# Delta rule with both token halves side by side, each with its own buffers and PSUM banks

**Trace summary.** How to read it: one execution, slowest core, us unless ns; L and a number is a source line. 1 busy time by engine, 2 the same in 40 slices (tenths; PEclk the granted TensorE clock), 3 DMA queues, 4 the chain that set the end, 5 groups by cost and what they waited for, 6 DMA issues and landing times.

```text
span 3147.4 us, 36813 instructions
## 1 busy us (share of the span) xinstructions
PE 2893.7 (92%) x13542; PEld 2439.9 (78%) x13542; DVE 1831.5 (58%) x2032; ACT 1307.4 (42%) x1523; POOL 172.5 (5%) x129
## 2 busy tenths in 40 slices
PE   7996767999898899999999969989797999999997
PEld 7995646878787788888888859868686888888885
DVE  6776532776674755554555557784467444444444
ACT  4444211344443455543444343433444434344442
POOL 0001311000000000000000000560000000000000
PEclk9998867999999999999999989997898999999998
DMA  8992000778582655555555539864074555555552
GB/s 288 296 324 101 1 0 0 268 244 283 197 302 98 236 176 185 173 187 188 187 186 187 187 114 323 276 227 147 1 241 148 187 187 187 187 187 187 187 186 95
DMA packets 291578, 579.26 MB, mean 184 GB/s; under 512 B 9040, under 2 KB 46064, under 8 KB 289936
## 3 DMA queue, kind: packets, MB, share of 16 engines
q1 hardware_dynamic: 289920, 565.03, 53.6%
q0 software_dynamic: 1552, 12.76, 1.1%
HBM read 575.66 MB, written 2.10 MB: 184 GB/s over the span
## 4 chain that ended last, share of the span: by engine, by line
PE 86%; DVE 8%; ACT 3%; issue 2%; POOL 1%; DMA 1%; DVEq 0%; SPq 0%; ACTq 0%; POOLq 0%
PE GP L772 25%; PE GP L774 25%; PE GP L773 25%; PE TA L748 2%; PE TB L431 1%; PE TB L748 1%; DVE wlo L1404 1%; DVE ada_acc L1392 1%; PE TA L1036 1%; PE GP L417 1%; ACT whi L1107 1%; PE TB L959 1%; PE TB L958 1%; PE TA L934 1%; PE TA L926 1%
## 5 line engine op out<-in xcount | busy, mean ns | idle before, releaser
L1404 DVE TENSOR_TENSOR wlo<-raw,whi 128x1024 fp32r<-128x1024 f32 (+2 forms) x904 | 1082.4, 1214 | 826.5 <-ACT whi L1107 814.4
L1107 ACT CAST whi<-raw 128x1024 fp32r<-128x1024 f32 (+2 forms) x904 | 922.3, 1030 | 1228.8 <-PE GP L774 1193.7
L772 PE MATMUL GP<-whi,hhi 128*128 128x512 f32 (+2 forms) x2752 | 1065.8, 387 | 24.3 <-DVE wlo L1404 18.5
L773 PE MATMUL GP<-wlo,hhi 128*128 128x512 f32 (+2 forms) x2752 | 1057.3, 384 | 0.0
L774 PE MATMUL GP<-whi,hlo 128*128 128x512 f32 (+2 forms) x2752 | 1057.3, 384 | 0.0
L772 PEld LDWEIGHTS GP<-whi,hhi 128*128 128x128 f32 x2752 | 520.5, 189 | 117.9 <-DVE wlo L1404 20.5
L774 PEld LDWEIGHTS GP<-whi,hlo 128*128 128x128 f32 x2752 | 519.8, 189 | 89.8
L773 PEld LDWEIGHTS GP<-wlo,hhi 128*128 128x128 f32 x2752 | 520.4, 189 | 88.0 <-issue 1.0
L1392 DVE SCALAR_TENSOR_TENSOR ada_acc<-raw,csig,ada_acc 128x512 f32<-128x512 f32 x360 | 284.5, 790 | 10.2
L772 PE MATMUL GP<-whi,f2hi 128*128 128x512 f32 x512 | 204.4, 399 | 0.0
L774 PE MATMUL GP<-whi,f2lo 128*128 128x512 f32 x512 | 202.5, 395 | 0.0
(11 more groups left out here) (311 smaller groups left out, 1978.8 us busy)
## 6 DMA issues: line engine op xcount, KB each, us to landing
raw<-in_w_up SPq DMA_DIRECT2D x108, 1024.0 KB, 5.3
raw<-in_w_down SPq DMA_DIRECT2D x108, 1024.0 KB, 5.1
raw<-in_w_ada SPq DMA_DIRECT2D x96, 1024.0 KB, 5.1
raw<-in_w_gate SPq DMA_DIRECT2D x44, 1024.0 KB, 5.2
raw<-in_w_in SPq DMA_DIRECT2D x48, 856.0 KB, 6.1
raw<-in_w_xkv SPq DMA_DIRECT2D x32, 1024.0 KB, 5.4
raw<-in_w_in SPq DMA_DIRECT2D x24, 1024.0 KB, 5.1
raw<-in_w_in SPq DMA_DIRECT2D x24, 864.0 KB, 4.9
```

Of the source, the lines that this page charges most:

```text
L772: pe.matmul(o, ahi[:, kt, t], whi[r][:, k, 0:q.width], start=first, stop=False)
L773: pe.matmul(o, ahi[:, kt, t], wlo[r][:, k, 0:q.width], start=False, stop=False)
L1107: nc.scalar.copy(whi[(2 * g + s) % NRING][:, :, 0:q.width], raw[j % NSLOT][:, 2 * s:2 * s + 2, 0:q.width])\
L1404: TTo(wlo[r][:, :, 0:q.width], raw[j % NSLOT][:, 2 * s:2 * s + 2, 0:q.width], whi[r][:, :, 0:q.width].bitcast(F32), ALU.subtract).then_inc ...
```

**Timings so far.**

| | us |
|---|---|
| time, median of 3 (lowest to highest) | 3149.22 (3146.02 to 3149.51) |
| the profiled execution, its own time | 3149.17 |
| span of its profile | 3147.4 |
| TensorE busy (share of the span) | 2893.7 (92%) |
| VectorE busy | 1831.5 (58%) |
| ScalarE busy | 1307.4 (42%) |
| GpSimd busy | 172.5 (5%) |
| mean granted TensorE clock, share of full speed | 0.943 |

**Reference program.**

```python
p = h @ w_in                       # u (pooled rows), q, k, v, z, two logits a head
qkv = silu(causal_dwconv(q, k, v));  q, k = l2_normalize(q) * Dh ** -0.5, l2_normalize(k)
gc = cumsum(g in the chunk);  decay = exp(where(causal, gc_i - gc_j, -inf))
l_mat = where(strict, beta * (k @ k.T) * decay, 0)
u_c, w_c = solve((I + l_mat), [v * beta, k * beta * exp(gc)])
attn = (q @ k.T) * decay;  q_dec = q * exp(gc);  k_dec = k * exp(gc_last - gc)
for each chunk:                    # 4 chunks of 64 tokens, in order
    v_new = u_i - w_i @ state
    o_i = qd_i @ state + attn_i @ v_new
    state = state * dec_i + kd_i.T @ v_new
o = rms_norm(o, norm_g) * silu(z)
x = x + concatenate([y_pool, o]) @ w_mix_out
```

**Patch.** Each half gets a set of temporaries (`DN[0]`, `DN[1]`) and a pair of PSUM banks (`AB[0]` is `TA`, `TB`; `AB[1]` is the four banks of `GP`). The room for the first set is that of the split weights (`ring`), so the first two units of `mix_out` are no longer split at the end of `w_in` (`ahead=False`) but near the end of the scan. Preparation, the levels and the products behind them run step by step for both halves in turn. The scan still takes the four chunks in order, but in two groups of four heads; the state alternates between two buffers, GpSimd writes the decayed state, the update of the state is issued before the output products, and chunk 0, whose state is zero, does without the products with it. The product with the mask `strict` is gone from VectorE (the level masks cut the same rows). Norm, gate and turn of the output are moved: the first half's are done in the scan, and the turns of both (`dn_turn`) come after the first two units of `mix_out`, which read only the pooled rows. VectorE and ScalarE follow the order of the TensorE code shown.

```diff
-        whi = [fixed(f"whi{i}", [P, 2, 512], F32R) for i in range(NRING)]
-        wlo = [fixed(f"wlo{i}", [P, 2, 512], F32R) for i in range(NRING)]
+        ring0 = (nc.sbuf_base + 31) // 32 * 32
+        ring = fixed("ring", [P, 2 * NRING, 1024])
+        whi = [nc.alloc_sbuf_tensor_at(f"whi{i}", [P, 2, 512], F32R, offset=ring0 + 4096 * i) for i in range(NRING)]
+        wlo = [nc.alloc_sbuf_tensor_at(f"wlo{i}", [P, 2, 512], F32R, offset=ring0 + 4096 * (NRING + i)) for i in range(NRING)]
...
-        ST, SQ = tmp[10], tmp[11]
+        rings = [ring[:, i, :].rearrange("p (a b) -> p a b", b=P) for i in range(2 * NRING)]
+        flat8 = flat[:, :].rearrange("p (a b) -> p a b", b=P)
+
+        def hd(hf, j):
+            return p1[:, hf, POOL_W + 1024 * j:POOL_W + 1024 * j + 1024].rearrange("p (a b) -> p a b", b=P)
+
+        SW = [p1[:, h, 0:1024].rearrange("p (a b) -> p a b", b=P) for h in range(2)]
+        keys = ("KB", "KBT", "KT", "QT", "DT", "LT", "YY", "TT", "MT", "AA", "SQ")
+        late = [ar(f"t{i}", [P, 8, P])[:, :, :] for i in range(8)]
...
@@ -684,28 +692,60 @@
                 g.tensor_tensor(cb, cb, csg[:, :, :], ALU.mult).then_inc(S("cv_m"), 1)
 
 
...
+            def joined(hf, e, level):
+                a = slice(4 * e, 4 * e + 4)
+                g.tensor_tensor(DN[hf]["MT"][:, a, :], DN[hf]["LT"][:, a, :], rows(level, 4), ALU.mult).then_inc(S("lv_m"), 1)
+
+            for hf in range(NH):
                 g.wait_ge(S("dn_lt"), hf + 1)
                 for e in range(2):
-                    joined(e, C("levels", 0, P))
-                g.wait_ge(S("dn_at_mm"), hf + 1)
-                g.tensor_tensor(k3, k3, cols(ex[:, 8:16], P), ALU.mult)
-                g.tensor_tensor(v3, v3, cols(beta[:, hf * 8:hf * 8 + 8], P), ALU.mult)
-                g.tensor_tensor(KB[:, :, :], KB[:, :, :], cols(ex[:, 0:8], P), ALU.mult).then_inc(S("dn_mul"), 1)
-                for lv in range(1, 6):
+                    joined(hf, e, C("levels", 0, P))
+            for lv in range(1, 6):
+                for hf in range(NH):
                     for e in range(2):
 
-                        g.wait_ge(*((S(f"lv_u{e}"), 6 * hf + 1) if lv == 1 else (S(f"lv_y{e}"), 5 * hf + lv - 1)))
-                        joined(e, C("levels", lv * P, P))
+                        g.wait_ge(*((S("lv_u"), 2 * hf + e + 1) if lv == 1 else (S("lv_y"), 4 * (lv - 2) + 2 * hf + e + 1)))
+                        joined(hf, e, C("levels", lv * P, P))
+                if 2 <= lv <= 3:
+                    hf = lv - 2
+                    v3, KB = hd(hf, 2), DN[hf]["KB"]
+                    g.tensor_tensor(v3, v3, cols(beta[:, hf * 8:hf * 8 + 8], P), ALU.mult)
+                    g.tensor_tensor(KB, KB, cols(ex[hf][:, 0:8], P), ALU.mult).then_inc(S("dn_mul"), 1)
+                if lv == 4:
+                    for hf in range(NH):
+                        k3 = hd(hf, 1)
+                        g.tensor_tensor(k3, k3, cols(ex[hf][:, 8:16], P), ALU.mult).then_inc(S("dn_kd"), 1)
...
+            def decayed(n):
+                old, new = SW[(n + 1) % 2], SW[n % 2]
+                hf, c = divmod(n, 2)
+                for e in range(2):
+                    a = slice(4 * e, 4 * e + 4)
+                    g.wait_ge(S(f"sc_u{e}"), n)
+                    if n >= 2:
+                        g.wait_ge(S("sc_o"), n)
+                    g.tensor_tensor(new[:, a, :], old[:, a, :], cols(ex[hf][:, 16 + 8 * c + 4 * e:20 + 8 * c + 4 * e], P), ALU.mult)\
+                        .then_inc(S(f"sc_d{e}"), 1)
+
...
+            AB = [halves(hf) for hf in range(NH)]
+            pe.wait_ge(S("gp_g"), 1)
+            pe.wait_ge(S("cv_e"), 6)
+            for hf in range(NH):
                 for j, m_ in enumerate(("upto", "after", "chunk0", "chunk1")):
-                    m = pe.matmul(TA[:, 8 * j:8 * j + 8], C(m_), gd, start=True, stop=True)
+                    m = pe.matmul(AB[hf][0][:, 0, 8 * j:8 * j + 8], C(m_), gdec[:, hf * 8:hf * 8 + 8], start=True, stop=True)
                 m.then_inc(S("dn_sum"), 1)
...
+                KB, B8 = DN[hf]["KB"], AB[hf][1]
                 pe.wait_ge(S("dn_tg"), hf + 1)
                 for b in range(2):
...
                 m.then_inc(S("dn_diff"), 1)
...
                 pe.wait_ge(S("dn_kb"), hf + 1)
                 for h in range(8):
...
                 pe.wait_ge(S("dn_dm"), hf + 1)
                 for h in range(8):
-                    m = turn(B8[:, h, :], KB[:, h, :])
+                    m = turn(AB[hf][1][:, h, :], DN[hf]["KB"][:, h, :])
                 m.then_inc(S("dn_t"), 1)
-                pe.wait_ge(S("dn_tc"), 4 * hf + 1)
+            for hf in range(NH):
+                pe.wait_ge(S("dn_tc"), 2 * hf + 1)
+                pe.wait_ge(S("dn_qn"), hf + 1)
                 for h in range(8):
-                    m = turn(A8[:, h, :], q3[:, h, :])
+                    m = turn(AB[hf][0][:, h, :], hd(hf, 0)[:, h, :])
                 m.then_inc(S("dn_t"), 1)
-                pe.wait_ge(S("dn_tc"), 4 * hf + 2)
+                pe.wait_ge(S("dn_tc"), 2 * hf + 2)
...
-                    m = pe.matmul(B8[:, h, :], KTt[:, h, :], KBT[:, h, :], start=True, stop=True)
+                    m = pe.matmul(AB[hf][1][:, h, :], DN[hf]["KT"][:, h, :], DN[hf]["KBT"][:, h, :], start=True, stop=True)
                 m.then_inc(S("dn_lt_mm"), 1)
...
+                    m = pe.matmul(AB[hf][0][:, h, :], DN[hf]["KT"][:, h, :], DN[hf]["QT"][:, h, :], start=True, stop=True)
                 m.then_inc(S("dn_at_mm"), 1)
+            for hf in range(NH):
                 pe.wait_ge(S("dn_lt"), hf + 1)
...
-                def level(lv, both):
+                        m = turn(AB[hf][1][:, h, :], DN[hf]["MT"][:, h, :])
+                    m.then_inc(S("lv_z"), 1)
+
...
+            def level(lv, both):
+                for hf in range(NH):
                     for e in range(2):
-                        pe.wait_ge(S(f"lv_m{e}"), lv + (6 * hf + 2))
-                        pe.wait_ge(S(f"lv_u{e}"), lv + (6 * hf + 1))
+                        pe.wait_ge(S("lv_m"), lv * 4 + (2 * hf + e + 5))
+                        pe.wait_ge(S("lv_u"), lv * 4 + (2 * hf + e + 1))
                         for h in range(4 * e, 4 * e + 4):
-                            m = pe.matmul(A8[:, h, :], MT[:, h, :], TT[:, h, :], start=True, stop=True)
-                        m.then_inc(S(f"lv_y{e}"), 1)
+                            m = pe.matmul(AB[hf][0][:, h, :], DN[hf]["MT"][:, h, :], DN[hf]["TT"][:, h, :], start=True, stop=True)
+                        m.then_inc(S("lv_y"), 1)
+                for hf in range(NH):
+                    YY, AA = DN[hf]["YY"], DN[hf]["AA"]
                     for e in range(2):
-                        pe.wait_ge(S(f"lv_yc{e}"), lv + (5 * hf + 1))
+                        pe.wait_ge(S("lv_yc"), lv * 4 + (2 * hf + e + 1))
                         if both:
                             for h in range(4 * e, 4 * e + 4):
-                                pe.matmul(B8[:, h, :], AA[:, h, :], YY[:, h, :], start=True, stop=True)
+                                pe.matmul(AB[hf][1][:, h, :], AA[:, h, :], YY[:, h, :], start=True, stop=True)
                         for h in range(4 * e, 4 * e + 4):
-                            m = pe.matmul(A8[:, h, :], YY[:, h, :], AA[:, h, :], start=True, stop=True)
-                        m.then_inc(S(f"lv_z{e}"), 1)
-
-                with loop(pe, 4) as lv:
-                    level(lv, True)
-                level(4, False)
+                            m = pe.matmul(AB[hf][0][:, h, :], YY[:, h, :], AA[:, h, :], start=True, stop=True)
+                        m.then_inc(S("lv_z"), 1)
+
+            with loop(pe, 4) as lv:
+                level(lv, True)
+            level(4, False)
+            for hf in range(NH):
+                pe.wait_ge(S("dn_mul"), hf + 1)
                 for e in range(2):
-                    pe.wait_ge(S(f"lv_u{e}"), 6 * hf + 6)
-                pe.wait_ge(S("dn_mul"), hf + 1)
+                    pe.wait_ge(S("lv_u"), 2 * hf + e + 21)
                 for h in range(8):
-                    pe.matmul(A8[:, h, :], AA[:, h, :], v3[:, h, :], start=True, stop=True)
+                    m = pe.matmul(AB[hf][0][:, h, :], DN[hf]["AA"][:, h, :], hd(hf, 2)[:, h, :], start=True, stop=True)
+                m.then_inc(S("dn_uu"), 1)
                 for h in range(8):
-                    m = pe.matmul(B8[:, h, :], KB[:, h, :], AA[:, h, :], start=True, stop=True)
+                    m = pe.matmul(AB[hf][1][:, h, :], DN[hf]["KB"][:, h, :], DN[hf]["AA"][:, h, :], start=True, stop=True)
                 m.then_inc(S("dn_uw"), 1)
-                pe.wait_ge(S("dn_uwc"), hf + 1)
-                for c in range(2):
-                    r = slice(64 * c, 64 * c + 64)
-                    n = 2 * hf + c
-                    pe.wait_ge(S("sc_u"), n + 1)
+            pe.wait_ge(S("dn_kd"), 2)
+            for n in range(4):
+                hf, c = divmod(n, 2)
```

(243 more changed lines are left out.)

118 lines of the change are left out of this document (33 added, 85 removed).

**Predicted.** The prediction took the delta rule to be bound by waits between engines, not by any one engine. Savings of 18 (preparation), 12 (levels) and 38 us (products, scan, output) sum to 68: 3149 becomes 3081 us, range 3060 to 3102.

**After the run.** Change in run time: -3.0%.

The changed kernel takes 3053.25 us (median of 8, 3048.44 to 3057.06) against 3149.36 us (median of 8, 3145.27 to 3149.98): 0.9698 of the time before, 95% interval 0.9687 to 0.9709, 96 us less. The profiled execution itself took 3058.82 us, the longest of the ten recorded, so its span of 3057.0 us is only 90.4 less than that of before. TensorE was busy 2859.5 us (94%), at a mean granted clock of 0.956.

What follows compares the result with a forecast made beforehand.

Steps and rivals of the forecast that it cites:

- The term for products, scan and output: Delta rule behind the levels: 108.7 us before, TensorE busy 70.2, would become 62 plus 8 of waits, 70; saved 38.
- the clock as an extra: Scan: a busier TensorE might keep a higher clock than 0.60 to 0.63, taking the kernel down to about 3060 us.
- Preparation: Start of each half of the delta rule: 34 plus 31.5 us before, estimated 48 for both side by side; saved 18.
- Levels: Delta rule behind preparation: 32 us per half, bound by TensorE alone side by side; 64 become 52, saved 12.
- The output behind two units of the projection: End of the delta rule: the output's norm hides behind two projection units, counted within the 38 us saved there.
- The strongest way to the other side: Levels' clock falls to 0.6 (88 us, not 52), preparation and scan overlap half (28, not 56): 3153 us; slower: chance 0.03.

**Why the prediction was wrong.**

The direction was right, and so was the mechanism as far as it went, TensorE working on one half while the other waits: 3081 us with 3060 to 3102 was forecast, the kernel takes 3053.25, so 96 us were saved and not 68. The main cause of the measured outcome is that TensorE hardly waits for the other engines in the delta rule any more, and that without these waits it mostly keeps its upper clock. Both show in the scan: 76 us before (42 and 34, TensorE busy 31.4 and 28.5, clock 0.60 and 0.56), 33.9 us after (busy 33.0, clock 0.92), which also lacks the first chunk's products with a zero state. With the scan's old order put back the changed kernel lost 25 us, 10 of waits and 14 of clock. With a few useless matmuls put into the waits of the old kernel, and nothing else, the clock of its scans rose to 0.98 and 1.00 and it took 26 us less (3123.86 us), 27% of what the change brought.

**The step that failed.** The stretch from the end of the levels to the end of the delta rule was forecast at 70 us after 108.7. The term for products, scan and output took the busy time of TensorE in the old profile, 70.2 us, as work that stays, and made it 62 by dropping the first chunk's products with a zero state; with 8 us of waits, 70. The stretch took 52.5 us net of the projection, of which TensorE was busy 42 (7.2 + 33.0 + 1.8). The 70.2 us had been measured at a clock of 0.60 to 0.63, and the change moved the same matmuls to the upper level: 3.60 us for eight heads became 1.89. The waits were sized right, 7.7 us for 8 (0.9 in the scan, 6.8 behind the turns); the other 2.8 us are the two early units of the projection, which took 13.4 us at a clock of 0.82 and save 10.6 later. The prediction named the clock as an extra that could lead down to about 3060; it belonged in the likeliest case, since the levels ahead of the scan, where TensorE hardly waits, ran at 0.92 in the same profile.

**Preparation: 24 us saved, 18 forecast.** I counted 41 us of TensorE work, again at a mixed clock (0.60 and 0.72); it was busy 33.5 us, the second part at 0.95. The 7 us of waits were as counted. Besides, not all of the gain is the overlap of the halves: with the halves one after the other they still took 5.1 and 6.3 us less than before. In the first of them the trace shows where: from the masks of the first level to the start of the levels 7.2 us instead of 11.2, since GpSimd's three products no longer stand between the masks, and one mask product of 1.2 us on VectorE is gone. In the chain of the old kernel they were plain to see, and I passed over them:

```profile
342.56 1.86 POOL p L697
344.42 2.31 POOL p L698
346.73 2.30 POOL t L699
```

Put back in the side by side form, the products of both halves moved the start of the levels by 10 us and the time by 5, give or take 6.

**Levels: 10 us saved, 12 forecast.** TensorE was busy 52.59 of 52.60 us, so its work alone set the end, as forecast. The reason for the size was not right: 64 us were to become 52 with a clock near 1, and the clock was 0.94, as in the second half before. The busy time fell from 56.5 us to 52.6 all the same, which no run took apart; that the number fits is partly luck. With preparation and levels one half after the other the kernel lost 21 us, which is what the overlap of both stages is worth (by the traces 13 us in preparation, 9 in the levels).

**The output behind two units of the projection: no gain.** I had the output's norm hide behind the first two units of the projection. It does, but then 8.6 us pass with 1.8 us of TensorE work until the third unit is split. With the projection beginning after the turns the ratio was the same, 0.9698.

**The strongest way to the other side** was a fall of the clock in the levels. It did not come: the unbroken stretch ran at 0.94, like the shorter ones.

What is left: the runs that undo one part each give 25 (form of the scan), 21 (overlap of preparation and levels), 5 (place of GpSimd's products) and 0 us (early projection), 51 of 96. The 26 us that the added matmuls won in the old kernel are no further share: they and the 25 of the scan's form hold the same gain of the clock in part. For the other 45 there are only the traces: the first half's output, 9.8 us with 2.0 us of TensorE work, is off the chain; the first chunk lost its wait and its products with a zero state; the products' copies (6.0 and 5.8 us with them before, 7.2 for both halves now) overlap. No run took these apart, nor the clock in them.

**What to carry to other kernels.**

Before a busy time is used as the floor of a stage, read the granted clock beside it: work measured at the lower level can halve once the waits around it are gone, so a stage full of short waits is worth more than the sum of the waits. A cheap test of that is to fill the waits with useless matmuls and time the kernel; they must not be longer than the waits, as twice as many brought only 13 us of the 26. And work that is hidden at the start of a stage gains nothing if the stage's next step still stands behind the same thing in an engine's program.

**What the runs showed of the hardware.**

A busy TensorE is not enough for the upper clock. In the kernel before it ran without a gap from 393.67 to 407.33 us on the scan's products (operands of 64 rows or 64 columns) at 0.50. With useless matmuls of 128 by 128 by 128 put into the waits of its scan, two records each (60 of them took 6.89 us, 0.115 each), the clock was 0.98 to 1.00 in the same products. In the changed kernel such products ran without a gap from 417.2 to 442.2 us at 1.00. Then came a gap of 0.9 us (442.2 to 443.1), at 445.6 the clock fell, in the middle of output products, and it came back in the projection, 5 us after its first matmul:

```profile
425.00:445.00 20.00, 19.12 (x123) 12.28 (x123) 9.89 (x12) 6.28 (x7) 11.31 (x6) 1.00 0.00 1
445.00:451.00 6.00, 6.00 (x22) 2.75 (x21) 3.94 (x5) 0.00 (x0) 0.00 (x0) 0.56 0.69 214
451.00:456.00 5.00, 5.00 (x13) 3.87 (x13) 3.44 (x4) 1.22 (x2) 3.42 (x1) 0.51 0.44 165
456.00:464.00 8.00, 8.00 (x37) 6.61 (x36) 1.42 (x2) 0.00 (x0) 0.00 (x0) 1.00 0.00 0
```

The same gap does not always bring the fall. Four profiles have this scan with the gap in it: the clock fell in two (the changed kernel, and the one with the halves one after the other), and stayed at 1.00 to the scan's end in two (the one with the projection behind the turns, and the one with GpSimd's products put back). That alone is 2 us between executions, 33.9 and 31.8 us for the scan.

The Trainium skill, "TensorE: Matmul & The Clock Gate", section "Part 1: The HAM clock gate (the "warmup" mystery)", says that the clock is at half unless activity releases it. The levels agree with it (0.92 to 0.94, with TensorE hardly waiting). Its account, by which sustained work brings the upper clock, is not borne out by the 13.7 us without a gap at 0.50; there the measurement decides. The small operands alone do not bring the clock down, as the 25 us at 1.00 show. Whether they keep a low clock from rising, or the gaps ahead of them do, was not tried: the added matmuls changed both.
